# Column tiles of 32 for the products by features of a decoder layer on eight cores

## The chip, the cores and the metric

One Trainium2 chip, all eight of its cores. Each core runs the same program on its own 64 tokens. The metric is the device time in microseconds of the slowest core.

## The reference

One layer of a hybrid decoder with 512 tokens, width 1024, 256 memory tokens and a feed-forward width of 2816, all in float32, and a last normalization. Cut to what matters:

```python
h = h + hybrid_mixer(rmsnorm(h, g_mix), w_in, b_forget, g_fox, g_moba, w_out)
h = h + memory_cross_attention(rmsnorm(h, g_cross), rmsnorm(mem, g_mem), w_q_mem, w_kv_mem, w_o_mem)
h = h + conv_glu_ffn(rmsnorm(h, g_ffn), w_up, conv_w, conv_b, w_down)
return rmsnorm(h, g_final)
```

`hybrid_mixer` projects to queries, keys and values of two groups of 8 heads of 64, attends in each in its own way, normalizes each group and multiplies by `w_out`. The cross-attention has 4 heads of 256. `conv_glu_ffn` multiplies by `w_up` (gates and ups), convolves the gates over three tokens, and multiplies by `w_down`.

## The kernel before

Every core reads the same stream of weights: 142 entries of 128 x 1024 numbers (512 KB), 130 of them weights, in the order in which they are used. SP issues them one after another (line 674) into 45 slots of on-chip memory, most of which are opened on the way, as other buffers fall free. Before an entry is issued into a slot, SP waits until the slot's earlier entry has been used (semaphore `used`, raised by the last matmul of a block) or cut.

Keys and values of all 512 tokens (and of the memory) are computed on every core, in three float32r products for each tile (`mm3`, lines 1381 to 1383), from weights that ScalarE and VectorE have cut into a high and a low part (lines 538 and 544). What belongs to a core's own tokens, 64 and the 2 before them (`TOK` = 66), is computed by features instead: the weights are the stationary operand, 128 x 128 numbers of them, and the moving rows are 66 (or 64) tokens of one 128-row piece of the activations. The result stands with features on the partitions and tokens along them. These products are plain float32. The helper `feature_rows` (line 1407 and on) takes one entry of the stream: 2 pieces k by 4 feature tiles f, 8 calls of matmul at line 1414, all into one bank of PSUM, over the four or more entries of a block of features.

They are, in the order of the program on TensorE, between key, value and attention work: the queries of the first group (4 entries), of the second group (4), the output projection `w_out` (8), the queries of the cross-attention (`wq`, 8), its output projection (`wom`, 8), and the gates and ups of the feed-forward part (`gates` and `ups`, 40 entries through `feature_rows` and 4 in a loop of their own at line 1659, where the last 256 gate features and the last 256 up features share an entry). Two smaller products have the same form: the values of the cross-attention (`xvalues`, line 1593) and the sum of squares over all features for the third normalization (line 1674, whose stationary operand is all ones).

Two places of the kernel have the 64 tokens or 64 features as the stationary columns: `values` (line 1487), where two heads of 64 stand side by side in the two halves of a bank, and `own_rows` (line 1639), the down projection, whose weights are the 256 moving columns and whose two halves of 256 output columns stand in the two halves of the partitions. The last two entries of the down projection (`DN_END`, line 1705) have one half of the partitions alone. Between the gates and the down projection, line 1687 adds the residual.

The order on TensorE is written out by hand: `first_steps` gives the list `PE_STEPS` for the first part, and straight code follows. Each block of 8 calls waits for its entry's landing, and its last matmul raises `used`.

Of the kernel before, what the change touches and what calls it, by code (L numbers as in the profile page):

```python
# [28 lines left out]
P = 128  # L29
# [14 lines left out]
TOK = OWN + CARRY  # L44
KT, NT, MT, FT = D // P, SEQ // P, MEM // P, FF // P
# [273 lines left out]
def hymba_layer(nc, stream, own, own_t, small, const, g_final, out):  # L319
    with ExitStack() as ctx:  # L320
        def sb(name, shape, dt=F32):
            return ctx.enter_context(nc.sbuf_tensor(name, shape, dt))
# [5 lines left out]
        PJ, SC, PT, YB = bank[0:3], bank[3:5], bank[5:7], bank[7]  # L328
# [21 lines left out]
        sq = sb("sq", [P, KT, TOK])  # L350
        ones_row = y_f[0:NH, :, :].rearrange("p k t -> p (k t)")[:, 0:SEQ]
        y_sq, y_acc = sq[:, 0, :], sq[:, 1:3, :]
        ones_all = sb("ones_all", [P, P])
# [53 lines left out]
        with in_turn() as sbt:  # L407
            xp_f = sbt("xp_f", [P, 2 * NX, TOK])
# [9 lines left out]
        with in_turn() as sbt:  # L418
            km_h, km_l = sbt("km_h", [P, KT, MEM], F32R), sbt("km_l", [P, KT, MEM], F32R)
            vm_f = sbt("vm_f", [P, MT, D])  # L420
# [19 lines left out]
        a_f = xot  # L440
# [73 lines left out]
        def chunk_ready(eng, c):  # L514
            if c in DIRECT:
                entry_landed(eng, RPOS[("w", c)])
            else:
                eng.wait_ge(split, SPLITS[RPOS[("w", c)]])

        def entry(r):  # L520

            s = SLOT[r]
            views = [raw[:, n, :] for n in range(6)] + [more[:, n, :] for n in (6, 7)] + \
                    [more_x[:, n, :] for n in range(2)] + [more_t[:, n, :] for n in range(2)] + \
                    [more[:, n, :] for n in range(4)] + [more_h[:, n, :] for n in range(8)] + \
                    [more[:, n, :] for n in (4, 5)] + [flat(k_s), flat(pr)] + [more_f[:, n, :] for n in (0, 2, 1, 3)] + \
                    [flat(lg)] + [more_w[:, n, :] for n in range(8)] + [more_m[:, n, :] for n in range(4)]
            return views[s]
# [476 lines left out]
        def _(dve):  # L1005
# [97 lines left out]
            for s in EW_STEPS:  # L1103
# [58 lines left out]
                elif kind == "V":  # L1162
                    _, g, c, i = s
                    f = slice(256 * c, 256 * (c + 1))
                    unit_done(dve, s)
                    if g == 1:
                        dve.wait_ge(y_done, NPAIR)
                    nc.vector.tensor_scalar(v_f[:, i, f], PJ[UPOS[s] % 3][:, 0:256], rinv(S_X, i), None, ALU.mult)\
                      .then_inc(pj_free, 1)
                elif kind == "YN":  # L1170
                    dve.wait_ge(y_stat, 1)
                    r_y = inv_rms_wide(dve, rms_y, YB[:, 0:2 * TOK], 2 * TOK, GW, flat(pr))
                elif kind == "S":
                    logits(s[1])
                elif kind == "N":
                    t = s[1]
                    rows = 16 if t % 5 == 0 else P
                    dve.wait_ge(p_exp, t + 1)
                    nc.vector.reciprocal(inv_s[0:rows, t:t + 1], sums[0:rows, t:t + 1]).then_inc(inv_ready, 1)
                    dve.wait_ge(inv_ready, t + 1)  # L1180
                    nc.vector.tensor_scalar(pr[0:rows, t % 2, :], pr[0:rows, t % 2, :], inv_s[0:rows, t:t + 1], None,
                                            ALU.mult).then_inc(p_norm, 1)
                elif kind == "Y":
                    n = s[1]
                    dve.wait_ge(y_done, n + 1)
                    nc.vector.tensor_copy(y_f[:, n, :], YB[:, 0:TOK]).then_inc(y_out, 1)
# [191 lines left out]
        def _(pe):  # L1378
            def mm3(o, sh, sl, mh, ml, start, stop):

                nc.tensor.matmul(o, sl, mh, start=start, stop=False)  # L1381
                nc.tensor.matmul(o, sh, ml, start=False, stop=False)  # L1382
                return nc.tensor.matmul(o, sh, mh, start=False, stop=stop)  # L1383
# [10 lines left out]
            def v_tile(c, o, a_h, a_l, t, signal_used):  # L1394
# [9 lines left out]
                    last.then_inc(used, 1)  # L1404
                return last

            def feature_rows(c, o, a, k0, first, last_k, w=TOK):

                chunk_ready(pe, c)
                wt = entry(RPOS[("w", c)]).rearrange("p (k n) -> p k n", n=512)  # L1410
                for j in range(2):
                    k = k0 + j
                    for f in range(4):
                        ins = nc.tensor.matmul(o[:, f * w:(f + 1) * w], wt[:, j, f * P:(f + 1) * P], a[:, k, 0:w],  # L1414
                                               start=k == first and f == 0, stop=k == last_k and f == 3)
                ins.then_inc(used, 1)

            def turn(o, src, rows):
# [96 lines left out]
            for k in range(KT):  # L1515
                pe.wait_ge(split, X_PIECE[k])
                nc.tensor.matmul(YB[0:ZLOW + NH, :], wf[:, k, :], x_l[:, k, :], start=k == 0, stop=False)
                last = nc.tensor.matmul(YB[0:ZLOW + NH, :], wf[:, k, :], x_h[:, k, :], start=False, stop=k == KT - 1)
# [4 lines left out]
                last = mm3(PJ[0][:, :], wh[:, k, :], wl[:, k, :], x_h[:, k, :], x_l[:, k, :], k == 0, k == KT - 1)  # L1523
            last.then_inc(used, 1)
            for s in PE_STEPS:
                if s in UPOS:
                    unit(s)
                elif s[0] == "Q":
                    _, g, j = s
                    if g == 0:  # L1530
                        pe.wait_ge(xo_scaled, 1)
                    else:
                        pe.wait_ge(lg_done, 4)
                    feature_rows(kq_chunk("Q", g, j), SC[1], xot, 2 * j, 0, KT - 1)
                elif s[0] == "RX":
                    pe.wait_ge(const_landed, 16)
                    turn_r(NT, 2)
                elif s[0] == "RM":
                    pe.wait_ge(pt_put, 5)
                    turn_r(MT, 3)  # L1540
                elif s[0] == "YN":

                    pe.wait_ge(y_summed, 2 * (NPAIR - 1))
                    pe.wait_ge(ones_ready, 1)
                    pe.wait_ge(y_out, 2 * NPAIR)
                    for e in range(2):
                        last = nc.tensor.matmul(YB[:, e * TOK:(e + 1) * TOK], ones_all[:, :], y_acc[:, e, :], start=True, stop=True)
                    last.then_inc(y_stat, 1)
                elif s[0] == "S":
                    scores(s[1])  # L1550
                elif s[0] == "T":
                    turn_p(s[1])
                elif s[0] == "Y":
                    values(s[1])
# [31 lines left out]
            def xvalues(hp):  # L1586
                pe.wait_ge(xp_put, hp + 1)
                pe.wait_ge(vm_put, 4 * (hp + 1))
                for e in range(4):
                    j = 2 * hp + e // 2  # L1590
                    f = slice(j * XD + (e % 2) * P, j * XD + (e % 2 + 1) * P)
                    for t in range(MT):
                        last = nc.tensor.matmul((PT[0], SC[0])[hp][:, e * TOK:(e + 1) * TOK], vm_f[:, t, f],  # L1593
                                                xp_f[:, 2 * j + t, :], start=t == 0, stop=t == MT - 1)
                last.then_inc(xv_done, 1)

            def wom(i):
# [9 lines left out]
            for k in range(KT):  # L1607
                last = nc.tensor.matmul(YB[0:TOK, 140:141], sq[:, k, :], ones, start=k == 0, stop=k == KT - 1)
# [8 lines left out]
            unit(("MV", 1, 1))  # L1617
            pe.wait_ge(qx_lo, 2)
            xvalues(0)
            turn_xp(1)  # L1620
            for c in range(2, 4):
# [21 lines left out]
            def gates(b, kks):  # L1643
                c0 = UP0 + 8 * b
                o = (SC[1], PT[0])[b % 2]
                if b >= 2:
                    pe.wait_ge(g_kept, 2 * (b - 1))
                for kk in kks:
                    if b == 0:
                        pe.wait_ge(a2_full, kk // 2 + 1)  # L1650
                    if b < NBLK - 1:
                        feature_rows(c0 + kk, o, a_f, 2 * kk, 0, KT - 1)
                        continue
                    chunk_ready(pe, c0 + kk)
                    wt = entry(RPOS[("w", c0 + kk)]).rearrange("p (k n) -> p k n", n=512)
                    for k in (2 * kk, 2 * kk + 1):
                        for f in range(4):
                            w, at = (TOK, f * TOK) if f < 2 else (OWN, 2 * TOK + (f - 2) * OWN)
                            ins = nc.tensor.matmul(o[:, at:at + w], wt[:, k % 2, f * P:(f + 1) * P], a_f[:, k, 0:w],  # L1659
                                                   start=k == 0 and f == 0, stop=k == KT - 1 and f == 3)  # L1660
                    ins.then_inc(used, 1)

            def ups(b):
# [7 lines left out]
            pe.wait_ge(sq2, 2)  # L1671
            pe.wait_ge(keep_ready, 1)
            for k in range(KT):
                nc.tensor.matmul(PJ[2][:, 0:TOK], ones_all[:, :], sq[:, k, :], start=k == 0, stop=k == KT - 1)  # L1674
            nc.tensor.matmul(PJ[2][:, TOK:2 * TOK], ones_all[0:TOK, :], keep_d[:, :], start=True, stop=True)\
              .then_inc(h2_stat, 1)
            for b in range(NBLK - 1):
# [133 lines left out]
```

## Time and profile before

| | us |
|---|---|
| median of 2 runs | 367.77 (367.28 to 368.26) |
| the profiled execution's own time | 359.63 |
| its span on the slowest core (core 0) | 357.3 |
| spans of the eight cores | 348.1 to 357.3 |
| TensorE busy | 341.5 (96%) |

The span runs from the first to the last instruction of the slowest core; the profiled execution's time holds 2.3 us more. A record is one instruction in the trace; PEld is the load of a stationary operand, PE the matmul. One call of matmul on float32 operands makes two loads and two matmuls, a float32r call one of each. In a form such as "128*128 128x66 f32" the first pair is rows times columns of the stationary operand, the second the moving operand. Ends of matmuls are modelled, starts are not, so a pace is read from starts.

### The profile page before, as it was taken

The page shows a single profiled execution, that of the slowest core. Times are in us where ns is not written, and L with a number is a line of the kernel's source. Part 1 is how long each engine was busy: PE and PEld are TensorE (multiplying, and loading weights), DVE is VectorE, ACT ScalarE, POOL GpSimd, SP SyncE. Part 2 cuts the span into 40 slices and gives each one's busy share as a digit, 9 for nine tenths or more (in the row PEclk, how much of TensorE's full clock was granted, in tenths as well). Part 3 has the DMA queues.
Part 4 walks back from the last instruction along what each step waited for, and adds up shares of the span by engine and source line. Part 5 has one row for each costly group of instructions (what it writes and reads, how often), then busy time and mean ns, then how long its engine had stood idle before and what let it go on. Part 6 is the DMA issues. An engine that isn't in the chain of part 4 may idle for free.

```text
span 357.3 us, 6517 instructions; the slowest of 8 cores (348.1 to 357.3 us)
## 1 busy us (share of the span) xinstructions
PE 341.5 (96%) x2718; PEld 315.2 (88%) x2718; DVE 143.6 (40%) x352; ACT 107.8 (30%) x204; POOL 35.0 (10%) x55
## 2 busy tenths in 40 slices
PE   7797999999999999999999999999999999999992
PEld 5476998987888899999999999999999999999660
DVE  2625878555734555565442045001142132021014
ACT  4656457266403334442030035200032021020003
POOL 3006910000200060230000000000000000000000
PEclk9999999999999999999998599999999999999998
DMA  6999973325109620999999998779999999100001
GB/s 143 321 313 333 300 233 118 119 63 173 59 18 307 207 61 17 287 322 312 349 339 326 307 360 298 266 223 334 308 315 332 347 326 323 57 2 0 2 0 29
DMA packets 21577, 76.40 MB, mean 214 GB/s; under 512 B 2411, under 2 KB 2539, under 8 KB 21549
## 3 DMA queue, kind: packets, MB, share of 16 engines
q1 hardware_dynamic: 21469, 75.73, 65.9%
q8 instruction: 21, 0.34, 0.4%
q0 software_dynamic: 80, 0.26, 0.2%
q14 instruction: 7, 0.06, 0.0%
HBM read 75.72 MB, written 0.26 MB: 213 GB/s over the span
## 4 chain that ended last, share of the span: by engine, by line
PE 85%; DMA 7%; DVE 3%; ACT 2%; issue 1%; SPq 1%; POOL 0%; DVEq 0%; ACTq 0%
PE bank L1414 36%; PE bank L1381 12%; PE bank L1382 11%; PE bank L1383 11%; PE bank L1639 5%; DMA raw<-stream 4%; DMA h<-own 3%; PE bank L1659 2%; PE bank L1419 2%; PE bank L1487 1%; PE bank L1593 1%; PE bank L1705 1%; PE bank L1453 1%; PE bank L1454 1%; PE bank L1674 1%
## 5 line engine op out<-in xcount | busy, mean ns | idle before, releaser
L1381 PE MATMUL bank<-w_h,x_l 128*128 128x256 f32 x128 | 35.8, 280 | 0.0
L1383 PE MATMUL bank<-w_h,x_h 128*128 128x256 f32 x128 | 35.5, 277 | 0.0
L1382 PE MATMUL bank<-w_l,x_h 128*128 128x256 f32 x128 | 35.5, 277 | 0.0
L544 DVE TENSOR_TENSOR w_l<-raw,w_h 128x1024 fp32r<-128x1024 f32 x21 | 25.8, 1241 | 21.5 <-ACT w_h L538 21.5
L1414 PE MATMUL bank<-xot,more_h 128*128 128x66 f32 (+1 forms) x224 | 31.5, 309 | 0.0
L1414 PEld LDWEIGHTS bank<-xot,more_h 128*128 128x128 f32 x224 | 30.9, 225 | 0.0
L975 ACT ACTIVATE y_f<-g_t,vec 128x64 f32<-128x64 f32 x22 | 7.9, 429 | 61.6 <-DVE g_t L1283 61.6
L1381 PE MATMUL bank<-x_h,w_l 128*128 128x512 f32 x64 | 25.5, 399 | 0.4 <-DVE w_l L544 0.4
L538 ACT ACTIVATE w_h<-raw 128x1024 fp32r<-128x1024 f32 x21 | 21.7, 1048 | 12.4 <-DMA raw<-stream 11.1
L1383 PE MATMUL bank<-x_h,w_h 128*128 128x512 f32 x64 | 25.2, 393 | 0.0
L1382 PE MATMUL bank<-x_l,w_h 128*128 128x512 f32 x64 | 25.1, 392 | 0.0
L1381 PEld LDWEIGHTS bank<-w_h,x_l 128*128 128x128 f32 x128 | 24.1, 189 | 0.5
L1382 PEld LDWEIGHTS bank<-w_l,x_h 128*128 128x128 f32 x128 | 24.0, 188 | 0.4
L1383 PEld LDWEIGHTS bank<-w_h,x_h 128*128 128x128 f32 x128 | 24.0, 188 | 0.0
L1414 PE MATMUL bank<-xot,raw 128*128 128x66 f32 (+1 forms) x192 | 22.6, 275 | 0.0
L1414 PEld LDWEIGHTS bank<-xot,raw 128*128 128x128 f32 x192 | 22.0, 192 | 0.1
L1381 PE MATMUL bank<-m_h,w_l 128*128 128x256 f32 x64 | 18.4, 288 | 0.0
L1381 PE MATMUL bank<-w_h,m_l 128*128 128x256 f32 x64 | 18.2, 285 | 0.0
L1383 PE MATMUL bank<-m_h,w_h 128*128 128x256 f32 x64 | 18.0, 282 | 0.0
L1382 PE MATMUL bank<-m_l,w_h 128*128 128x256 f32 x64 | 18.0, 282 | 0.0
L1382 PE MATMUL bank<-w_l,m_h 128*128 128x256 f32 x64 | 18.0, 280 | 0.0
L1383 PE MATMUL bank<-w_h,m_h 128*128 128x256 f32 x64 | 17.9, 280 | 0.0
(257 smaller groups left out, 674.7 us busy)
## 6 DMA issues: line engine op xcount, KB each, us to landing
raw<-stream SPq DMA_DIRECT2D x47, 512.0 KB, 11.2
more<-stream SPq DMA_DIRECT2D x34, 512.0 KB, 14.7
more_h<-stream SPq DMA_DIRECT2D x24, 512.0 KB, 14.6
more_f<-stream SPq DMA_DIRECT2D x8, 512.0 KB, 14.1
more_w<-stream SPq DMA_DIRECT2D x8, 512.0 KB, 10.5
more_x<-stream SPq DMA_DIRECT2D x6, 512.0 KB, 15.4
more_m<-stream SPq DMA_DIRECT2D x4, 512.0 KB, 17.3
raw<-stream SPq DMA_DIRECT2D x6, 256.0 KB, 7.0
```

Source lines behind the costliest of these rows:

```text
L538: nc.scalar.activation(cut_slot(c)[0], entry(r), ACT.Copy).then_inc(rounded, 1)
L544: nc.vector.tensor_tensor(o_l, entry(r), o_h.bitcast(F32), ALU.subtract).then_inc(split, 1)
L975: ins = nc.scalar.activation(g_c[:, b % 2, f, :], g_t[:, b % 2, f, CARRY:TOK], ACT.Identity, scale=col(V_CW + 2 * FT + 4 * b + f), bias=co ...
L1381: nc.tensor.matmul(o, sl, mh, start=start, stop=False)
L1382: nc.tensor.matmul(o, sh, ml, start=False, stop=False)
L1383: return nc.tensor.matmul(o, sh, mh, start=False, stop=stop)
L1414: ins = nc.tensor.matmul(o[:, f * w:(f + 1) * w], wt[:, j, f * P:(f + 1) * P], a[:, k, 0:w], start=k == first and f == 0, stop=k == last_k ...
L1419: return nc.tensor.transpose(o, src, ident[0:rows, 0:rows])
L1453: nc.tensor.matmul(both, carried_of(qc, j), k_l[:, j, :], start=first, stop=False)
L1454: last = nc.tensor.matmul(both, carried_of(qc, j), k_h[:, j, :], start=False, stop=end)
L1639: ins = nc.tensor.matmul(o[a * OWN:(a + 1) * OWN, 0:256], own(k), w[:, j, a * 256:(a + 1) * 256], start=False, stop=k == last_k)
L1659: ins = nc.tensor.matmul(o[:, at:at + w], wt[:, k % 2, f * P:(f + 1) * P], a_f[:, k, 0:w], start=k == 0 and f == 0, stop=k == KT - 1 and f ...
```

## The change

A new helper `four_tiles` takes one product with a stationary tile of 128 x 128 and makes four of it: the stationary columns n x 32 to n x 32 + 32, into the partitions of the same numbers, each with the same moving rows. The four places with full tiles call it: `feature_rows`, the loop of the last gates and ups, `xvalues` and the sum of squares. The start and stop marks go to all four. Nothing else changes; the waits and the `used` signals stand where they stood, and the instructions of the other engines are in the same order.

```diff
+            def four_tiles(o, w, a, start, stop):
+
+                for n in range(4):
+                    f = slice(n * P // 4, (n + 1) * P // 4)
+                    ins = nc.tensor.matmul(o[f, :], w[:, f], a, start=start, stop=stop)
+                return ins
+
             def feature_rows(c, o, a, k0, first, last_k, w=TOK):
...
                     for f in range(4):
-                        ins = nc.tensor.matmul(o[:, f * w:(f + 1) * w], wt[:, j, f * P:(f + 1) * P], a[:, k, 0:w],
-                                               start=k == first and f == 0, stop=k == last_k and f == 3)
+                        ins = four_tiles(o[:, f * w:(f + 1) * w], wt[:, j, f * P:(f + 1) * P], a[:, k, 0:w],
+                                        k == first and f == 0, k == last_k and f == 3)
                 ins.then_inc(used, 1)
...
                     for t in range(MT):
-                        last = nc.tensor.matmul((PT[0], SC[0])[hp][:, e * TOK:(e + 1) * TOK], vm_f[:, t, f],
-                                                xp_f[:, 2 * j + t, :], start=t == 0, stop=t == MT - 1)
+                        last = four_tiles((PT[0], SC[0])[hp][:, e * TOK:(e + 1) * TOK], vm_f[:, t, f],
+                                         xp_f[:, 2 * j + t, :], t == 0, t == MT - 1)
...
-                            ins = nc.tensor.matmul(o[:, at:at + w], wt[:, k % 2, f * P:(f + 1) * P], a_f[:, k, 0:w],
-                                                   start=k == 0 and f == 0, stop=k == KT - 1 and f == 3)
+                            ins = four_tiles(o[:, at:at + w], wt[:, k % 2, f * P:(f + 1) * P], a_f[:, k, 0:w],
+                                            k == 0 and f == 0, k == KT - 1 and f == 3)
...
             for k in range(KT):
-                nc.tensor.matmul(PJ[2][:, 0:TOK], ones_all[:, :], sq[:, k, :], start=k == 0, stop=k == KT - 1)
+                four_tiles(PJ[2][:, 0:TOK], ones_all[:, :], sq[:, k, :], k == 0, k == KT - 1)
```

What stands on TensorE in the queries of the cross-attention, between the two halves of features, before the change (xot is the normalized activation, more_h a part of the stream's slots, cst the constants, sq the squares; a call is one row here, with stationary columns x moving columns):

```order
L1414 MATMUL bank<-xot,more_h 128x66 [waits landed16,a1_full]
L1414 MATMUL bank<-xot,more_h 128x66 x7
L1414 MATMUL bank<-xot,more_h 128x66 [waits landed17,a1_full]
L1414 MATMUL bank<-xot,more_h 128x66 x7
L1608 MATMUL bank<-cst,sq 66x1 [waits sq1]
L1608 MATMUL bank<-cst,sq 66x1 x7
L1414 MATMUL bank<-xot,more_h 128x66 [waits landed18,a1_full]
```

And in the same place of the changed kernel:

```order
L1411 MATMUL bank<-xot,more_h 32x66 [waits landed16,a1_full]
L1411 MATMUL bank<-xot,more_h 32x66 x31
L1411 MATMUL bank<-xot,more_h 32x66 [waits landed17,a1_full]
L1411 MATMUL bank<-xot,more_h 32x66 x31
L1615 MATMUL bank<-cst,sq 66x1 [waits sq1]
L1615 MATMUL bank<-cst,sq 66x1 x7
L1411 MATMUL bank<-xot,more_h 32x66 [waits landed18,a1_full]
```

The calls of a block go from 8 to 32, with 32 stationary columns instead of 128; the 8 calls on the squares between them stay whole, so TensorE goes out of the column tiles and into them again. The waits stand on the first call of each block as before.

At the end of the gates and ups, before the residual (h_t) and the down projection (hid_f, the hidden features), the kernel before:

```order
L1659 MATMUL bank<-xot,raw 128x66 [waits landed5]
L1659 MATMUL bank<-xot,raw 128x66
L1659 MATMUL bank<-xot,raw 128x64 x2
L1659 MATMUL bank<-xot,raw 128x66 x2
L1659 MATMUL bank<-xot,raw 128x64 x2
L1687 MATMUL bank<-cst,h_t 64x128 [waits g_kept]
L1687 MATMUL bank<-cst,h_t 64x128 x3
```

And the changed kernel:

```order
L1411 MATMUL bank<-xot,raw 32x66 [waits landed5]
L1411 MATMUL bank<-xot,raw 32x66 x7
L1411 MATMUL bank<-xot,raw 32x64 x8
L1411 MATMUL bank<-xot,raw 32x66 x8
L1411 MATMUL bank<-xot,raw 32x64 x8
L1694 MATMUL bank<-cst,h_t 64x128 [waits g_kept]
L1694 MATMUL bank<-cst,h_t 64x128 x3
```

Here too each call has become four, with 66 or 64 moving columns, and the residual of 64 stationary columns follows unchanged.

## Rows read from the trace of the kernel before

**Rows 1.** The page: spans, busy times, and the chain that ended last by line

```profile
span 357.3 us, 6517 instructions; the slowest of 8 cores (348.1 to 357.3 us)
...
PE 341.5 (96%) x2718; PEld 315.2 (88%) x2718; DVE 143.6 (40%) x352; ACT 107.8 (30%) x204; POOL 35.0 (10%) x55
...
PE bank L1414 36%; PE bank L1381 12%; PE bank L1382 11%; PE bank L1383 11%; PE bank L1639 5%; DMA raw<-stream 4%; DMA h<-own 3%; PE bank L1659 2%; PE bank L1419 2%; PE bank L1487 1%; PE bank L1593 1%; PE bank L1705 1%; PE bank L1453 1%; PE bank L1454 1%; PE bank L1674 1%
```

**Rows 2.** Stages: us, busy of PE PEld DVE ACT POOL, clock, DMA share, GB/s

```profile
165.00:192.00 27.00, 27.00 (x249) 27.00 (x247) 11.26 (x27) 4.13 (x8) 0.00 (x0) 1.00 1.01 342
192.00:204.00 12.00, 12.00 (x67) 12.00 (x66) 1.97 (x11) 0.00 (x0) 0.00 (x0) 0.56 0.99 306
204.00:231.00 27.00, 26.34 (x215) 26.17 (x216) 8.90 (x16) 9.88 (x21) 0.00 (x0) 0.94 0.92 324
231.00:256.00 25.00, 25.00 (x227) 25.00 (x225) 2.16 (x5) 1.32 (x3) 0.75 (x1) 1.00 0.87 269
256.00:305.00 49.00, 49.00 (x442) 49.00 (x440) 14.41 (x59) 8.68 (x21) 0.00 (x0) 1.00 0.99 328
305.00:329.00 24.00, 24.00 (x221) 23.93 (x222) 4.30 (x16) 1.93 (x6) 0.00 (x0) 1.00 0.01 5
```

**Rows 3.** Last issues of the stream; waits of SP's queue

```profile
289.22 2.11 SPq L674 DMA_DIRECT2D more<-stream  x2
...
SPq L674 <- PE bank L1414: 77.8, 43, 15.2
```

**Rows 4.** TensorE over time, 312 to 318 us: start, duration, what

```profile
312.25 3.73 PE L1414 MATMUL bank<-xot,raw 128*128 128x66 f32 x32
315.82 1.95 PE L1414 MATMUL bank<-xot,more_x 128*128 128x64 f32 x16
317.61 1.95 PE L1414 MATMUL bank<-xot,more 128*128 128x64 f32 x16
```

**Rows 5.** Lines 1414 and 1487: ns min/median/max, first and last start

```profile
L1414 PEld LDWEIGHTS bank<-xot,raw x192: 186/192/192, 33.7 to 315.7; 128*128 128x128 f32 x192
...
L1487 PEld LDWEIGHTS bank<-pt,v_f x128: 132/138/138, 71.5 to 157.6; 128*64 128x64 f32 x128
L1487 PE MATMUL bank<-pt,v_f x128: 222/222/272, 71.5 to 157.7; 128*64 128x66 f32 x128
```

**Rows 6.** Line 1487 over time: the stretch, its first 0.05 us

```profile
101.95 0.69 PE L1487 MATMUL bank<-pt,v_f 128*64 128x66 f32 x16
...
101.95 0.28 PE L1487 MATMUL bank<-pt,v_f 128*64 128x66 f32 x2
```

**Rows 7.** TensorE in order of time, 326 to 350 us

```profile
326.54 1.95 PE L1659 MATMUL bank<-xot,raw 128*128 128x66 f32 x16
328.42 1.09 PE L1687 MATMUL bank<-cst,h_t 128*64 128x128 f32 x16
...
344.02 1.03 PE L1639 MATMUL bank<-lg,hid_f 128*64 128x256 f32 x8
...
348.33 1.89 PE L1705 MATMUL bank<-more,hid_f 128*64 128x256 f32 x8
```

**Rows 8.** Records of line 1414 alone, up to 166 us and in all

```profile
0.00:166.00 166.00, 14.67 (x128) 14.45 (x128) 1.00 0.62 192
...
0.00:358.00 358.00, 135.26 (x1152) 134.58 (x1152) 0.98 0.67 213
```

**Rows 9.** Records of the three other changed lines

```profile
320.00:330.00 10.00, 7.31 (x64) 7.23 (x64) 1.00 0.00 0
...
L1593 PE MATMUL bank<-xp_f,vm_f x32: 275/275/296, 218.2 to 236.9; 128*128 128x66 f32 x32
...
L1674 PE MATMUL bank<-sq,ones_all x16: 275/275/275, 254.9 to 256.5; 128*128 128x66 f32 x16
```

**Rows 10.** The chain that ended last, 102 to 110 us

```profile
102.64 1.94 PE bank L1414 x16
...
104.60 4.68 DMA raw<-stream
```

## The prediction

> **What bounds the kernel now.** I read the page first. The slowest core has a span of 357.3 us, TensorE is busy 96% of it and its weight loads 88%, and of the chain that ended last 36% is line 1414 alone, the helper that the diff touches [rows 1]. A reader should see that no other engine is above 40%. Then the stages. From 165 to 329 us PE has 0.66 us of idle time in all, while the transfers run at 306 to 342 GB/s up to 231 us, at 269 in the next stage, and are over at 305; after that PE works some 45 us alone on what has landed [rows 2]. The last two entries of the stream are issued at 289 to 291 us, and SP's queue waits for products of line 1414 in 43 places, 77.8 us in all: the stream stands still because its slots are full [rows 3]. So PE bounds the kernel and the weights are far ahead of it. The question is how much faster PE gets, and what the stream allows then.
>
> **What one weight tile costs now.** A float32 product shows as two weight loads and two matmuls: the 8 calls of an entry are 16 records. 32 records with 66 moving columns, from 312.25 to 315.82, take 111.6 ns each; 16 with 64 columns, from 315.82 to 317.61, take 111.9 [rows 4]. The pace doesn't fall with the moving columns, so the matmul doesn't set it; the load of 128 weight columns does. A load of 128 columns is recorded with 192 ns, one of 64 with 138 [rows 5]: 54 ns less for 64 columns fewer, 0.85 ns a column, which makes about 108 ns for 128.
>
> **What column tiles do.** Two places of the kernel have two column tiles of 64. The first is line 1487, with 66 moving columns as in the changed products. Two of its matmuls have started within the first 0.05 us, and all 16 take 0.69 us from first start to last end [rows 6]. The last lasts 222 ns, so it starts at 0.47; less the 50 ns by which the first is longer (272 against 222 [rows 5]), seven steps of a pair take 0.42: 60 ns a pair. A pair covers the 128 columns for which a record of line 1414 takes 111.6. The second place is the cleaner control: 8 records of 64 by 256 columns on one tile (line 1705) take 1.89 us, 8 of the same shape on two tiles in turn (line 1639) 1.03 [rows 7]. Less the 0.38 us of the last one, that is 1.51 over 7 steps, 216 ns a record, against 0.65 over 3 steps, 217 ns for two. Two column tiles work fully beside each other, loads and matmuls both.
>
> **The cost of four.** The 1152 records of line 1414 [rows 8], the 64 of line 1659 and the 32 and 16 of lines 1593 and 1674 [rows 9] make 1264. Each becomes four with 32 weight columns. At 0.85 ns a column such a load is some 27 ns, so the 66 moving columns are the limit of each tile. No row has four tiles. The bounds: not under the 60 ns of the pair, since each tile streams the same 66 columns, and not over four of them one after another, 240 ns. I take the nearest row, the pair: 60 ns, 51.6 saved a record.
> - After 166 us stand 1152 − 128 = 1024 records of line 1414 [rows 8] and the 112 of the other lines, 1136 in all: 58.6 us.
> - The 128 records before 166 us are half first and half second queries. The first wait for transfers that land shortly before their use; I count 0.8 us. Behind the second stands a chain: their first 16 records (1.94 us), a transfer into the slot that these free (4.68 us), and ScalarE's work on it [rows 10]. The 16 records become 1.0 us, and only these 0.9 count; the rest becomes idle time of PE. Together 1.7; the bounds are 0 and 128 × 51.6 = 6.6.
> - Into column tiles and out of them: from 326.54 to 328.42 are 1.88 us, of which 16 × 0.1116 = 1.79 is work [rows 7], so 0.09 is lost on going in; I take the same for coming out. The changed products stand in some nine stretches between others: 9 × 0.2 = 1.8 lost.
>
> PE alone would end the span at 357.3 − 58.6 − 1.7 + 1.8 = 298.8.
>
> **What the stream allows.** From 165 us on it moves 27 × 342 + 12 × 306 + 27 × 324 + 25 × 269 + 49 × 328 [rows 2], 44.5 MB. At 342 GB/s throughout, where the DMA engines' share is already 1.0, that lasts 130 us, to 295; at 324 it lasts 137, to 302. The hole at 231 to 256 closes, since SP's queue waits for slots [rows 3] and PE frees them earlier. I take 297. Behind the last landing stand the last entry's matmuls and the end, 357.3 − 348.33 = 9.0 us [rows 7]. That gives 306, later than PE's own 298.8: in the last entries PE waits for weights, which it never does now. The bound becomes the transfers, and some 7 us of PE's gain are hidden by them.
>
> The execution is then at 306 + 2.3 (359.63 against 357.3) = 308.3. The median of the runs shown, 367.77, is 8.1 above the profiled execution. If that surplus is PE at lower clocks, the transfers' bound hides it; if everything scales, it stays at 2.3%. I carry half of it, 3.5: **312 us**.
>
> What lies around it costs nothing as long as VectorE keeps up: it has 14.4 us of work in the 49 us from 256 to 305 [rows 2], 29%. With entries of 0.96 us instead of 1.79 its share goes to 55%; only if it reached 100% would PE wait for banks.
>
> **A rule against it.** The 16 matmuls of line 1487 come at 29 ns each on average (0.47 us for 16 [rows 6]); whether the queue in front of PE can give them faster for long is not in the trace. The Trainium skill, in "TensorEngine Tiling (Array Packing)", section "Instruction Overhead", puts an overhead of about 60 cycles on each matmul and warns against making tiles out of a dimension that is already small. In "TensorE: Matmul & The Clock Gate", section "Wait — 56ns, not 53.3ns?", it says that successive starts are never under 25 ns. By that page's figure four take 100 ns, 11.6 less than now for 1136 records, and the profiled execution would be at about 348, an estimate. As far as two tiles go, the trace disagrees: two matmuls have started within the same 0.05 us with their loads [rows 6], and the second tile costs nothing.
>
> **Rivals.**
> - A, slower: the supply is the limit. 1264 records become 5056 loads and 5056 matmuls through one queue. The best stretch in the trace has 29 ns a matmul [rows 6]. If that is what the queue can give, or if only two of four tiles overlap, four take 117 to 120 ns: 1264 × 5.4 = 6.8 us lost, and 1.8 for going in and out, 368.3 for the profiled execution, 376 for the median. It decides from 111.6 / 4 = 27.9 ns a matmul on. For it: nothing in the trace goes faster for longer than 16 matmuls. Against: those 16 come just as fast as their moving columns allow, so they show no limit of the queue.
> - B, much slower: four tiles don't overlap at all, 240 ns for four: 1264 × 128 = 162 us more, 524. Both places with two tiles speak against it.
> - C, in between: a supply of 20 to 25 ns a matmul, 80 to 100 for four. At 90, 1136 × 21.6 = 24.5 us are saved: 357.3 − 24.5 − 1.0 + 1.8 + 2.3 = 336, 340 for the median.
> - D, as forecast, but with a slower stream or more clock lost. Between 192 and 204 us the granted clock is 0.56 [rows 2], for the most part the lower of its levels, 1.2 GHz. If PE's new idle time brings that about in other places too, or if the stream keeps to 306 GB/s, the end is at 318 to 332.
>
> **Chances.** The forecast 0.68 (303 to 320), D 0.07, C 0.12, A 0.09, B 0.04. A difference within 2% is about what a measurement of this kernel can't tell from none; only the mild end of A is there: same 0.03, slower 0.10, faster 0.87. The range takes in the forecast, D and the better half of C, 302 to 338; below it is the case that the stream is faster and PE alone sets the end, above it A, B and the rest of C.
>
> **What would show it.** In the profile of the changed kernel: 64 records an entry in place of 16, in 0.96 us where the weights have landed (1.3 us and more would be C, 1.8 A). Waits of PE in the last entries, ended by transfers, and the last issue of the stream well before 289. Transfers at 320 to 342 GB/s without the hole, up to about 297 us. Idle time of PE after the second queries, at some 107 to 110 us. The prediction is wrong if the entries take over 1.2 us, and wrong in its bound if PE never waits for the stream.

## The result, and the profile after

The changed kernel takes 402.05 us (median), the kernel before 366.31: a ratio of 1.101, interval 1.092 to 1.111. It is 10% slower, where 312 us had been forecast. Ratios, here and below, compare only executions in the faster of the chip's two states, so a ratio is not always the quotient of the two medians beside it.

The page of the changed kernel, lines that answer to [rows 1] (the slowest of the eight cores here is core 6):

```profile
span 400.0 us, 14101 instructions; the slowest of 8 cores (391.0 to 400.0 us)
...
PE 301.7 (75%) x6510; PEld 267.4 (67%) x6510; DVE 143.3 (36%) x352; ACT 108.1 (27%) x204; POOL 33.8 (8%) x55
...
PE   8796899999879999944865997336655566545992
...
PEclk9899899999999999965787999676888888999997
...
q8 instruction: 51, 0.84, 0.9%
...
PE 70%; issue 22%; DMA 4%; DVE 2%; ACT 1%; SPq 1%; POOL 0%; DVEq 0%; ACTq 0%
```

TensorE has become less busy, 301.7 us for 341.5, and its work is no longer the bound: 22% of the chain that ended last is "issue", time in which it waited for nothing that the profile names, neither a semaphore nor a transfer of data. The tenths show where: from the 18th slice on, in the second half of the kernel, where most of the changed products stand. The granted clock sags in much of it too.

What these gaps are, the view of TensorE over time shows (start, duration, what, and in brackets the idle time before it and its releaser). First a stretch of the gates and ups in which the stream of weights is over:

```profile
345.07 1.37 PE L1411 MATMUL bank<-xot,more_w 128*32 128x64 f32 x82 [1.82 <-issue]
...
346.28 0.79 PE L1411 MATMUL bank<-xot,more_m 128*32 128x64 f32 x42
348.80 2.05 PE L1411 MATMUL bank<-xot,more_m 128*32 128x64 f32 x128 [1.73 <-issue]
352.35 1.41 PE L1411 MATMUL bank<-xot,more_m 128*32 128x66 f32 x82 [1.51 <-issue]
```

Between two gaps stand 128 matmuls each time (82 + 2 + 2 + 42 in the first), with their 128 loads 256 instructions. Their starts run over 1.8 us: 14 ns a matmul, 57 ns for four tiles, as good as the prediction wanted. Then nothing for as long again. Block follows block in 3.73 and 3.55 us, and the seven blocks from 345.07 to 370.63 take 3.65 us each. The same in an earlier stretch, where the stream runs:

```profile
255.25 0.54 PE L1411 MATMUL bank<-y_f,more_x 128*32 128x66 f32 x10 [6.57 <-issue]
...
262.08 0.37 PE L1411 MATMUL bank<-y_f,k_s 128*32 128x66 f32 x10 [3.08 <-issue]
...
270.24 2.31 PE L1411 MATMUL bank<-y_f,more 128*32 128x66 f32 x75 [4.72 <-issue]
```

Here a block of 256 takes 6.8 and 8.2 us. Counted over all of TensorE's instructions, each of these gaps stands a multiple of 256 behind the one before it. The view of waits has 33 of them at this line (us in total, times, longest), and one more of 4.6 us at line 1381, right behind changed products:

```profile
PE bank L1411 <- issue: 79.7, 33, 6.6
PE bank L1381 <- issue: 4.6, 1, 4.6
```

The page names the counterpart, and the page of the kernel before had it as well, in a line that I did not read. The part on DMA queues (packets, MB, share) of the kernel before says

```profile
q8 instruction: 21, 0.34, 0.4%
```

21 packets, 16 KB each: one for every 256 of TensorE's instructions (2718 loads and as many matmuls before, 5436 / 256 = 21.2; 6510 and 6510 now, 50.9). The engine's instructions come from memory through a DMA queue of their own. When 256 instructions last 14.3 us (128 x 111.6 ns [rows 4]), TensorE does not stop for it. At 1.8 us the next packet is not there in time; the experiments test this.

The stages (columns as in [rows 2]):

```profile
165.00:205.00 40.00, 24.94 (x836) 23.45 (x834) 13.37 (x39) 4.44 (x8) 0.00 (x0) 0.74 0.89 295
205.00:245.00 40.00, 33.87 (x611) 33.08 (x615) 8.86 (x16) 10.35 (x22) 0.00 (x0) 0.88 0.75 234
245.00:340.00 95.00, 51.19 (x2335) 47.74 (x2323) 14.33 (x54) 7.68 (x18) 0.75 (x1) 0.80 0.76 243
340.00:369.00 29.00, 16.12 (x1022) 14.82 (x1022) 6.18 (x24) 3.70 (x10) 0.00 (x0) 1.00 0.02 5
```

TensorE works 51 of the 95 us from 245 to 340. The account of the span, 42.7 us longer: TensorE's idle time rose from 15.8 to 98.3 us, nearly all of it these gaps (84.3 us with the one at line 1381), and its busy time fell by 39.8 us. There were 1264 x 51.6 ns = 65.2 us less to do, so some 25 us are lost while TensorE is busy. That last figure is worked out, and its cause is not shown. I put most of it down to the granted clock, 0.74 to 0.88 in three of these stages, where it was 0.94 to 1.00 but for 12 us [rows 2]. In the last stage the clock is full, and TensorE still works only 16 of 29 us, so the clock is not what makes the gaps.

### The profile page after: what moved, and what is told of

It reads as the page before. It is cut to its first block, busy times and chain, and to the rows that moved or that the text cites. A ratio compares the mean times of both kernels' runs of the same rounds, so it can differ in the third digit from the quotient of the medians.

```text
span 400.0 us, 14101 instructions; the slowest of 8 cores (391.0 to 400.0 us)
## 1 busy us (share of the span) xinstructions
PE 301.7 (75%) x6510; PEld 267.4 (67%) x6510; DVE 143.3 (36%) x352; ACT 108.1 (27%) x204; POOL 33.8 (8%) x55
## 4 chain that ended last, share of the span: by engine, by line
PE 70%; issue 22%; DMA 4%; DVE 2%; ACT 1%; SPq 1%; POOL 0%; DVEq 0%; ACTq 0%
PE bank L1411 25%; PE bank L1381 12%; PE bank L1382 12%; PE bank L1383 12%; PE bank L1646 4%; DMA raw<-stream 4%; PE bank L1426 1%; PE bank L1494 1%; PE bank L1712 1%; SPq L671 1%; PE bank L1460 1%; PE bank L1461 0%; PE bank L1524 0%; PE bank L1525 0%; PE bank L1467 0%
## 5 line engine op out<-in xcount | busy, mean ns | idle before, releaser
L1411 PE MATMUL bank<-xot,more 128*32 128x66 f32 (+1 forms) x768 | 15.7, 232 | 13.8 <-issue 13.8
L1411 PE MATMUL bank<-xot,raw 128*32 128x66 f32 (+1 forms) x832 | 17.3, 240 | 11.0 <-issue 11.0
L1411 PE MATMUL bank<-xot,more_h 128*32 128x66 f32 (+1 forms) x896 | 18.7, 244 | 8.6 <-issue 8.6
L1411 PE MATMUL bank<-y_f,more 128*32 128x66 f32 x512 | 15.8, 314 | 11.2 <-issue 11.2
L1411 PEld LDWEIGHTS bank<-xot,more 128*32 128x32 f32 x768 | 13.7, 117 | 14.9 <-issue 14.9
L1411 PEld LDWEIGHTS bank<-xot,raw 128*32 128x32 f32 x832 | 15.4, 123 | 12.2 <-issue 11.9
L1411 PEld LDWEIGHTS bank<-xot,more_h 128*32 128x32 f32 x896 | 16.8, 125 | 9.6 <-issue 9.5
L1411 PEld LDWEIGHTS bank<-y_f,more 128*32 128x32 f32 x512 | 14.6, 172 | 11.8 <-issue 11.8
L1381 PE MATMUL bank<-w_h,m_l 128*128 128x256 f32 x64 | 19.5, 305 | 0.0
L1382 PE MATMUL bank<-w_l,m_h 128*128 128x256 f32 x64 | 19.2, 299 | 0.0
```

Source lines behind the costliest of these rows:

```text
L1411: ins = nc.tensor.matmul(o[f, :], w[:, f], a, start=start, stop=stop)
```

## The experiments

Theory S (supply): TensorE's instructions are fetched in pieces of 256, the next one when the current one is begun, and the time of a fetch is a floor under the time of 256 instructions. Such 256 instructions are called a piece below, and the idle time in front of one a stop. Its rivals: T, the stops belong to column tiles that overlap; K, the lower clock makes the loss.

### Blocks of products by themselves: m_paces

The kernel before, with eight blocks of products of ones appended behind its last matmul, and 28 loads of the stream repeated beside the last two of them. The diff shows two of the blocks. The blocks take nothing out of the computation.

```diff
+            for i in range(256):
+                f = slice(i % 4 * 32, i % 4 * 32 + 32)
+                nc.tensor.matmul(SC[0][f, 0:TOK], ones_all[:, f], m, start=True, stop=True)
...
+            for i in range(256):
+                f = slice(i % 4 * 32, i % 4 * 32 + 32)
+                nc.tensor.matmul(SC[0][f, 0:16], ones_all[:, f], m[:, 0:16], start=True, stop=True)
```

> The kernel before with blocks of products behind its last one, on TensorE alone: 96 whole products (128 columns by 66 moving), 256 on two column tiles of 64 in turn, 256 on four of 32, 256 on four with 16 moving columns, 128 on one tile of 32, 128 on one tile with 2 moving columns; then, while 28 entries of the stream are copied again, 512 on four tiles and 256 on two. Theory S (supply: TensorE's instructions are fetched in pieces of 16 KB, 256 of them, and the next piece isn't there in time): in the quiet blocks on four tiles a stop after every 256 instructions, 3.6 us from piece to piece whatever the moving columns, though 256 instructions are 1.8 us of work; no stop with two tiles (3.84 us of work a piece), with one tile (7.5 us) or whole (14.3 us). Beside the copies 5 to 9 us a piece, for two tiles as well. Theory T (the stops come from four tiles working beside each other on one bank): stops in the blocks with four tiles only, in other places than each 256th instruction, and as long beside the copies as without. Theory K (TensorE's lower clock makes the loss): no stops while the granted clock is full, and stops or double pace where it is low.

TensorE over time in this kernel, core 7 (L1723 two tiles, L1726 four tiles, L1729 four tiles with 16 moving columns, L1731 and L1733 one tile with 66 and 2, L1737 four tiles beside the copies):

```profile
371.17 15.15 PE L1723 MATMUL bank<-ones_all 128*64 128x66 f32 x512
386.26 2.84 PE L1726 MATMUL bank<-ones_all 128*32 128x66 f32 x180
390.02 2.05 PE L1726 MATMUL bank<-ones_all 128*32 128x66 f32 x128 [0.92 <-issue]
393.47 2.05 PE L1726 MATMUL bank<-ones_all 128*32 128x66 f32 x128 [1.41 <-issue]
...
401.20 1.91 PE L1729 MATMUL bank<-ones_all 128*32 128x16 f32 x128 [1.56 <-issue]
405.20 1.91 PE L1729 MATMUL bank<-ones_all 128*32 128x16 f32 x128 [2.09 <-issue]
409.21 1.91 PE L1729 MATMUL bank<-ones_all 128*32 128x16 f32 x128 [2.10 <-issue]
...
414.02 17.18 PE L1731 MATMUL bank<-ones_all 128*32 128x66 f32 x255
431.03 10.34 PE L1733 MATMUL bank<-ones_all 128*32 128x2 f32 x255
...
447.90 2.05 PE L1737 MATMUL bank<-ones_all 128*32 128x66 f32 x128 [1.44 <-issue]
456.01 3.75 PE L1737 MATMUL bank<-ones_all 128*32 128x66 f32 x128 [6.07 <-issue]
463.58 2.31 PE L1737 MATMUL bank<-ones_all 128*32 128x66 f32 x74 [3.82 <-issue]
```

As S has it. Two tiles: 512 matmuls in 15.15 us, 3.8 us for 256 instructions, and no stop in four pieces. Four tiles: a stop after each 128 matmuls, 3.5 to 4.0 us a piece. With 16 moving columns in place of 66 the piece takes 4.00 us just the same, so the work inside a piece does not matter. Beside the copies 8.1 and 7.6 us, later 6.5 to 7.3. The last block, on two tiles, began at 493 us, when the copies were over, so what two tiles do beside copies is left to the runs below. One tile alone (8.6 and 5.2 us for 256 instructions) has no stop. And against K, the granted clock and the DMA share (last three columns, with GB/s) of the quiet stretches:

```profile
386.00:398.00 12.00, 7.72 (x484) 7.15 (x484) 0.00 (x0) 0.00 (x0) 0.00 (x0) 1.00 0.02 4
401.00:413.00 12.00, 5.79 (x388) 5.47 (x392) 0.00 (x0) 0.00 (x0) 0.00 (x0) 0.50 0.01 4
```

At full clock and at the lower level the pieces come alike, 3.5 to 4.0 us. So the clock does not make the stops.

### Four tiles only where the stream is over: e_late

```diff
-                        ins = four_tiles(..., k == first and f == 0, k == last_k and f == 3)
+                        ins = four_tiles(..., k == first and f == 0, k == last_k and f == 3, c >= UP0 + 32)
```

The last 12 entries go as four tiles, all others as whole products.

> Four tiles for the last 12 entries alone (the last gates and ups), where the stream is over and the granted clock was full in the kernel before; all else whole. 12 entries are 1536 instructions, six pieces. Theory S: 3.6 us a piece makes 1.8 us an entry, just what a whole entry takes (1.79): 362 to 368 us, no gain, with stops of 1.8 us at each piece. Theory T: stops that are not tied to the count. Theory K and my prediction: 12 x 0.83 = 9.9 us gained, 355 to 358 us.

Measured: 365.34 us beside 365.76, ratio 1.012 (1.004 to 1.019). No gain. TensorE in these entries:

```profile
319.01 1.23 PE L1413 MATMUL bank<-xot,raw 128*32 128x66 f32 x68 [1.37 <-issue]
...
322.56 0.25 PE L1413 MATMUL bank<-xot,more_x 128*32 128x64 f32 x3 [1.48 <-issue]
...
326.01 0.31 PE L1413 MATMUL bank<-xot,k_s 128*32 128x64 f32 x5 [1.46 <-issue]
...
329.84 1.16 PE L1413 MATMUL bank<-xot,more 128*32 128x64 f32 x67 [1.73 <-issue]
```

3.5 to 3.8 us a piece, which is 1.8 us an entry of 128 instructions: just what a whole entry took [rows 4]. All that the tiles save goes into waiting for the next piece.

### Two tiles: e_two

```diff
-                for n in range(4):
-                    f = slice(n * P // 4, (n + 1) * P // 4)
+                for n in range(2):
+                    f = slice(n * P // 2, (n + 1) * P // 2)
```

> All changed products on two column tiles of 64 instead of four of 32: 2528 loads and 2528 matmuls instead of 5056 and 5056. Theory S: 3.84 us of work in a piece of 256 instructions, no stops once the stream is over, stops of 1 to 5 us a piece while it runs: 335 to 365 us. Theory T: two tiles have no stops, 60 ns a pair throughout, and the time is what I had predicted for four, 306 to 316 us. Theory K: as T as long as the clock stays full.

Measured: 340.49 us, ratio 0.943 (0.935 to 0.951). Half the instructions turn 10% slower into 6% faster. The change over from the stream to quiet, on TensorE, and the stages before and behind 301.3 us:

```profile
286.42 3.95 PE L1411 MATMUL bank<-xot,more_w 128*64 128x66 f32 x127 [2.25 <-issue]
293.43 0.74 PE L1411 MATMUL bank<-xot,more_w 128*64 128x64 f32 x19 [3.07 <-issue]
...
301.28 0.81 PE L1411 MATMUL bank<-xot,more_m 128*64 128x66 f32 x20 [3.89 <-issue]
301.91 3.24 PE L1411 MATMUL bank<-xot,raw 128*64 128x66 f32 x64
304.93 1.52 PE L1411 MATMUL bank<-xot,more_x 128*64 128x64 f32 x32
```

```profile
252.40:301.30 48.90, 30.27 (x896) 29.29 (x895) 11.07 (x43) 6.43 (x17) 0.00 (x0) 0.94 0.98 330
301.30:311.90 10.60, 10.60 (x310) 10.60 (x312) 3.10 (x12) 1.85 (x5) 0.00 (x0) 0.84 0.03 10
```

Beside the stream (DMA share 0.98) seven pieces take 48.9 us, 7.0 each, though they are 3.8 us of work at full clock, and there two tiles bring nothing: four entries in 7.0 us, where whole products need 4 x 1.79 = 7.1. Without the stream they run without a stop.

### Half of the products: e_half and e_alt_four

e_half makes four tiles of every second feature tile, e_alt_four of every second entry. Both have 80 instructions an entry on average. They differ only in how often TensorE goes from whole products to tiles.

```diff
-                        ins = four_tiles(..., k == first and f == 0, k == last_k and f == 3)
+                        ins = four_tiles(..., k == first and f == 0, k == last_k and f == 3, f % 2 == 0)
```

> Four tiles for every second feature tile (f = 0 and 2, and for the two small loops), the other products whole: 80 instructions an entry in place of 128, in 1.34 us of work, 4.3 us a piece of 256. Theory S: few stops when the stream is over, stops of 1 to 4 us a piece while it runs, 345 to 375 us, no better than two tiles, which have 64 instructions an entry. Theory T: half of the stops of the changed kernel and half of its gain in work, about 366 + (402 - 366) / 2 = 384 us. Theory K: 338 to 345 us, since TensorE stays busy and its clock full.

> Four tiles of 32 in every second entry, the others whole: as many instructions as e_half (160 for two entries), but two changes between whole and tiles for two entries in place of sixteen. Theory S: pieces of 7 us beside the stream for 1.6 pairs of entries, 4.4 us for two entries that took 3.58: 380 to 410 us, near the changed kernel. If the changes between whole and tiles are what made e_half 491, this is some 80 us and more below it. If e_half was slow for its count, this is 480 to 500 too.

Measured: e_half 490.89 us, ratio 1.364 (1.350 to 1.379); e_alt_four 371.90, ratio 1.027 (1.011 to 1.042). None of my three theories had e_half above 384. The page of e_half:

```profile
PE 474.4 (97%) x4686; PEld 369.8 (76%) x4686; DVE 143.6 (29%) x352; ACT 107.7 (22%) x204; POOL 33.6 (7%) x55
...
PEclk9999999999999995867996555555555555555698
```

It has almost no stops (TensorE is busy 97%), so it was another cost, and a second thing beside the supply: a turn of one whole product and one on four tiles takes 1.00 us there, at the lower clock. That e_alt_four, with the same count, is 119 us faster puts it on the going in and out of tiles. e_alt_four itself came out under its range (380 to 410), with 8 stops only, 11.8 us in all. Why there are so few is not settled. From 262 to 286 us its clock is at the lower level, and there the work of a piece alone lasts some 7 us and more. But a later piece, from 292.3 to 297.4 us, took 5.1 us beside the stream and had no stop, so 7 us is an average and not a fixed time.

### The price of a change, and two tiles beside copies: m_mixed

Blocks behind the kernel before again:

```diff
+            for i in range(32):
+                part(1, 0)
+                for n in range(4):
+                    part(4, n)
```

> The kernel before with blocks behind its last product. Quiet: 48 whole products; 32 times one whole and one on four tiles of 32; 48 whole; 48 times one whole and one on two tiles of 64; 48 whole. Then, while 40 entries of the stream are copied again: 32 whole, 256 halves on two tiles, 256 on one tile of 32 with 2 moving columns, 48 whole, 128 on one tile, 128 on two. Theory S says nothing of a cost of going from tiles to whole and back: 223 + 112 = 335 ns a turn with four tiles (0.1 us more by my prediction's 0.09 each way: 0.5 us), 223 + 120 = 343 ns with two. If the switch itself is what cost e_half 120 us, a turn with four tiles is 0.6 us and more at full clock. Beside the copies S expects 7 us from piece to piece for two tiles (3.84 us of work) and for one tile with 2 moving columns (5.2 us of work and no stop when it is quiet), and no stop for whole products. If the stops belonged to tiles that overlap, one tile would have none.

In the 32 turns of one whole product and one on four tiles, the starts of the whole products are 0.62 us apart as long as the clock is full, and 1.00 us once it has fallen: the same 1.00 as in e_half. The work alone is 0.223 + 0.057 x 2 = 0.34 us. Two changes cost 0.28 us together, 0.14 each, and e_half has them within every entry. The clock fell during these turns (at 376 us) and stayed at its lower level through the blocks of whole products behind them. So most of what this kernel was to tell beside the copies was measured at the lower clock. For two tiles it stands: with their stops, the pieces start 7.0 us apart, and the mean clock there was 0.81 (pieces first, then the two stages, columns as above):

```profile
494.29 5.56 PE L1722 MATMUL bank<-ones_all 128*64 128x66 f32 x128 [2.29 <-issue]
501.31 3.95 PE L1722 MATMUL bank<-ones_all 128*64 128x66 f32 x128 [1.46 <-issue]
508.33 5.78 PE L1722 MATMUL bank<-ones_all 128*64 128x66 f32 x128 [3.06 <-issue]
...
358.10:378.00 19.90, 19.90 (x308) 14.76 (x307) 0.00 (x0) 0.00 (x0) 0.00 (x0) 0.94 0.01 2
485.00:512.30 27.30, 20.48 (x513) 19.94 (x513) 0.00 (x0) 0.00 (x0) 0.00 (x0) 0.81 1.01 322
```

### The count without overlapping tiles: m_count

```diff
+            part(1, 0).then_inc(micro, 1)
+            for i in range(32):
+                part(1, 0)
+            for i in range(256):
+                part(4, 0, 2)
+            for i in range(192):
+                part(2, i % 2)
```

> The kernel before, then on TensorE one whole product, which also starts 40 copies of stream entries, 32 whole products, 256 on ONE tile of 32 columns with 2 moving columns (1024 instructions, nothing overlaps with another tile), 192 on two tiles of 64 in turn (768 instructions), 64 whole. m_paces had the one tile without a stop when it was quiet. Theory S: beside the copies about 7 us from piece to piece for the one tile too, with a stop at each 256th instruction as long as 256 of them are less than 7 us of work (5.2 us at the clock of m_paces, less at full clock), the same 7 us for the two tiles, and no stop in the whole products. Theory T: no stops with one tile, since nothing overlaps. If the clock falls to its lower level here, 256 instructions on one tile are themselves near 7 us and the run tells nothing on that block.

On the slowest core the clock was at its lower level in the block on one tile, 6.8 us for 256 instructions, and there was no stop, as the last sentence foresaw. On core 2 the fetches were slower than that:

```profile
363.56 6.99 PE L1722 MATMUL bank<-ones_all 128*32 128x2 f32 x128 [1.26 <-issue]
371.12 18.86 PE L1722 MATMUL bank<-ones_all 128*32 128x2 f32 x384 [0.58 <-issue]
392.45 3.85 PE L1722 MATMUL bank<-ones_all 128*64 128x66 f32 x85 [2.48 <-issue]
```

One tile, nothing that overlaps, and stops of 1.26 and 0.58 us at the 256th instruction, the one piece following the other in 7.6 us. In the block on one tile cores 0, 3 and 4 have stops of 0.6 to 1.3 us as well, core 1 has one of 0.2 us, cores 5 to 7 none. T falls: the count is enough. Each core's two tiles show stops of 0.4 to 3.1 us, and the whole products behind them, still beside the copies, none.

### A version that keeps to the floor: e_alt and e_mix

If 256 instructions take some 7 us beside the stream whatever they are, they should hold 7 us of work. e_alt has two tiles, but every second entry whole while the stream runs; e_mix two of five entries whole, for four entries longer.

```diff
-                        ins = four_tiles(..., k == first and f == 0, k == last_k and f == 3)
+                        ins = four_tiles(..., k == first and f == 0, k == last_k and f == 3,
+                                         1 if WO0 <= c < UP0 + 32 and c % 2 else 2)
```

> Two tiles of 64 as in e_two, but every second entry whole while the stream runs (odd entries from the output projection to the 32nd of the gates and ups): 96 instructions for two entries in 2.75 us of work, 7.3 us a piece of 256, above the 7 us that a piece takes beside the stream. Theory S: no stops, the stream's end sets the time, 308 to 325 us, faster than two tiles everywhere (340). If going in and out of tiles costs much (the rival to S for e_half): 2 x 0.3 us more for each pair of entries, 335 to 350 us. If the count had nothing to do with it, fewer tiles could only be slower than 340.

> As e_alt, but only two of five entries whole in place of one of two, and up to the 36th of the gates and ups: 256 instructions for five entries in 6.9 us of work with the changes between them, just at the 7 us of a piece beside the stream. Theory S: PE's work falls by 28 x 0.06 = 1.7 us and the late stops of e_alt (1.1 and 3.6 us) go: 327 to 333 us, same or slightly under e_alt (333), with stops under 1 us at some pieces. If the limit were softer than S has it, up to 8 us less.

Measured: e_alt 332.87 us, ratio 0.921 (0.914 to 0.929); e_mix 332.93, ratio 0.912 (0.902 to 0.921). e_alt is 7.6 us under e_two though it makes fewer tiles. A limit on the count explains it: on the slowest core e_two has 14 stops, 34.3 us in all, and e_alt 2, 4.3 us. The stages of e_alt:

```profile
231.00:256.00 25.00, 25.00 (x416) 23.84 (x415) 8.57 (x34) 5.43 (x12) 0.00 (x0) 1.00 1.00 315
256.00:280.00 24.00, 24.00 (x386) 22.91 (x385) 6.09 (x25) 3.71 (x10) 0.00 (x0) 1.00 1.00 332
280.00:300.00 20.00, 15.73 (x394) 15.26 (x395) 5.30 (x21) 2.27 (x6) 0.00 (x0) 0.87 0.98 324
```

No idle time and a full clock up to 280 us. Where two tiles go on alone from entry 32 of the gates and ups, the stream still runs, and the stops are back (0.9 and 3.3 us). Before that, from 242 to 281 us, a pair of entries takes 3.01 us, for 2.75 of work: 0.13 a change. e_mix came out in its range and no better, with stops of 0.9 to 2.8 us in the gates and ups where I had expected under 1. For e_alt I had expected 308 to 325 and the stream's end as the bound. It missed that by 8 us: the transfers are over at 302 us, but TensorE then still has the last gates and ups and most of the down projection before it, 29 us. Both are nearly full here, and TensorE is still the later one.

## Why the prediction was wrong

The step that failed is the supply. The prediction took the 60 ns for four tiles as a pace that lasts, and put the supply of instructions at nothing in its sum, though it had said "whether the queue in front of PE can give them faster for long is not in the trace" and had priced that as rival A. In place of 60 ns, four tiles took 114 ns in the quiet part (3.65 us for 32 of them), and 163 ns on average from 245 to 340 us (95 us for 2335 matmuls). It failed twice over.

- **The evidence was on the page.** 21 packets on an instruction queue, 16 KB each, against the count of TensorE's instructions: 256 a packet. The 14.3 us of 256 instructions show that a fetch may take that long unseen. The changed kernel asks for one in 1.8 us while the stream takes the DMA engines' whole share. The bound that I should have kept open is a fetch of some microseconds, for a transfer of 512 KB takes 4.68 us beside the same stream [rows 10].
- **A rate was looked for, and it is a block.** Rival A put the threshold at 27.9 ns a matmul and its worst case at 29 to 30 ns, since nothing in the trace goes faster for longer than those 16 matmuls [rows 6]. The instructions do come at 14 ns a matmul, for 128 matmuls, and then stop. On average they come at 3.65 us / 128 = 29 ns in the quiet part, which is A's figure by chance, and at 53 and 64 ns in the blocks of 6.8 and 8.2 us beside the stream. That is near B's figure (240 ns for four, 60 a matmul), again by chance, as B's cause, tiles that do not overlap, is not there. So A had the direction and 376 us, and the measured 402 is above it.

The Trainium skill, in "Runtime: NRT & Kernel Launch", section "Instruction fetch mechanics", says that instructions are refilled in blocks of 16 KiB, 256 of them, the next one while the current one runs. The blocks of 256 are what the traces here show. It also says that crossing a block is mostly hidden; that holds for whole products (14.3 us a block, no stop) and fails at 1.8 us, where the 33 stops of the changed kernel are up to 6.6 us long and 2.4 on average.

The other steps:

- **What bounds the kernel, and what a weight tile costs**: TensorE bounds it, and the load of 128 columns sets the pace. Two tiles agree with both: in the quiet block of m_paces they take 59 ns a pair (15.15 us for 256 pairs) where a whole record has 111.6.
- **60 ns for four tiles**: right within a block (57). The Trainium skill, in "TensorEngine Tiling (Array Packing)", section "Instruction Overhead", puts about 60 cycles on each matmul. Four tiles do not pay that one after another: within a block the trace has 14 ns a matmul. Nor does the least distance of 25 ns between starts, which the prediction quotes beside it, hold from tile to tile.
- **Going in and out, 0.09 us each**: too small, 0.13 for two tiles (e_alt) and 0.14 for four (m_mixed). Nine stretches make it small here, 2.5 us and not 1.8. The term grows where a kernel mixes within an entry: e_half has 304 turns, at 0.28 some 85 us at full clock, and its clock fell as well.
- **TensorE alone would end at 298.8**: this is the sum that fell with the supply. 84.3 us of gaps stand in its place, and some 25 us that are lost while TensorE is busy, for the most part, I think, to the lower clock.
- **The stream becomes the bound**: it did not come to be asked. The stream had 0.76 of the DMA engines from 245 to 340 us and waited for TensorE as before, 126.2 us in 48 places at the changed line. Its estimated end of 297 was near what e_alt shows, 302. The tail of 9.0 us behind it was wrong there, 29, since TensorE was still behind.
- **More clock lost (rival D)**: it happened, at 0.74 to 0.88 over 175 us. D had tied it to new idle time of PE, which I expected from waits for weights; the idle time was that of the stops. From 250 to 286 us the granted clock falls to its lower level five times, each time within or right behind a stop of 3 us or more. That the stops bring it about is likely and not shown by an experiment: in the last stage stops of 1.5 to 1.8 us leave it full, and in m_mixed it falls without any stop.

What stays open: why a fetch takes 7 us beside the stream and under 4 without it. In the trace of the changed kernel (core 6) the packet itself takes 0.9 to 2.0 us on its queue beside the stream and 0.9 to 1.4 without it, and after a stop TensorE goes on 2.2 to 3.1 us behind the packet's start in both. What differs is when the packet starts: 1.0 to 1.4 us behind the first instruction of the block before in the quiet part, up to 5.9 us behind it beside the stream. So the delay lies mostly ahead of the packet, and what makes it is open. Nor is it shown why the clock stays low for tens of microseconds after the mixed blocks.

## What to carry to other kernels

Count instructions, not only array time: work out how long 256 instructions of the engine last after the change, and hold it against what a fetch takes. Beside a stream that fills the DMA engines, 256 instructions of TensorE took 7 us on average here, without it 3.5 to 4.0, and nothing that is saved below that comes back. Make the fewest tiles that reach it (here two, mixed with whole products entry by entry, 332.9 us for 366), and change between tiles and whole products seldom.

## What the runs showed of the hardware that I had not expected

- TensorE stops at each 256th instruction if the 256 before it took less than the fetch of the next: 3.5 to 4.0 us with quiet DMA engines, at either clock and with 66 or 16 moving columns; for the most part 6.2 to 8.2 beside a stream that fills them (e_two, m_paces), on one tile as on two or four.
- Four column tiles of 32 columns do run beside each other fully, loads and matmuls at 14 ns a matmul.
- A whole product behind tiles, and tiles behind it, cost 0.14 us a change with four tiles (0.62 us a turn for 0.34 of work) and 0.13 with two (3.01 us a pair of entries for 2.75).
- With such changes all along, the granted clock of e_half was at its lower level from 260 to 461 us, though the trace shows TensorE busy throughout.
